# Sixteen small matmuls of zeros ahead of the first product of a decoder layer

**Trace summary.** How to read it: one execution, slowest core, us unless ns; L and a number is a source line. 1 busy time by engine, 2 the same in 40 slices (tenths; PEclk the granted TensorE clock), 3 DMA queues, 4 the chain that set the end, 5 groups by cost and what they waited for, 6 DMA issues and landing times.

```text
span 373.8 us, 6330 instructions; the slowest of 8 cores (372.3 to 373.8 us)
## 1 busy us (share of the span) xinstructions
PE 363.3 (97%) x2484; PEld 337.2 (90%) x2484; DVE 266.8 (71%) x410; ACT 215.4 (58%) x349; POOL 41.3 (11%) x68
## 2 busy tenths in 40 slices
PE   4999999999999999999999999999999999999994
PEld 3888888898999999999999999999999998888883
DVE  3594469588777786655799999988888887445321
ACT  4762695888355536545486668666566655434313
POOL 1002103200233350011322000000000000000001
PEclk9999999999999999999999999999999999999999
DMA  7999233355555516656454466665555554555302
GB/s 183 319 317 293 110 115 112 112 170 167 178 187 200 164 67 189 189 188 221 168 173 140 158 196 189 220 200 196 170 177 195 194 170 169 188 205 170 112 2 112
DMA packets 19326, 65.29 MB, mean 175 GB/s; under 512 B 2272, under 2 KB 3424, under 8 KB 19168
## 3 DMA queue, kind: packets, MB, share of 16 engines
q1 hardware_dynamic: 19152, 64.87, 53.4%
q10 hardware_dynamic: 144, 0.01, 0.0%
HBM read 63.82 MB, written 1.05 MB: 174 GB/s over the span
## 4 chain that ended last, share of the span: by engine, by line
PE 96%; DMA 1%; issue 1%; DVE 0%; ACT 0%; POOLq 0%; POOL 0%; ACTq 0%
PE ps L800 90%; PE ps L904 3%; PE ps L848 1%; DMA par<-scales 1%; PE ps L849 1%; PE ps L1003 0%; PE ps L824 0%; PE ps L863 0%; PE ps L861 0%; PE ps L830 0%; DVE scratch L742 0%; ACT w_hi L362 0%; POOLq L69 0%; POOL r_out L749 0%; PE ps L871 0%
## 5 line engine op out<-in xcount | busy, mean ns | idle before, releaser
L472 DVE TENSOR_TENSOR w_lo<-w_raw,w_hi 128x1024 fp32r<-128x1024 f32 x112 | 138.6, 1241 | 69.2 <-ACT w_hi L317 68.7
L317 ACT ACTIVATE w_hi<-w_raw 128x1024 fp32r<-128x1024 f32 x112 | 117.8, 1055 | 96.2 <-PE ps L800 93.9
L800 PE MATMUL ps<-operand_a,w_hi 128*128 128x258 f32 x768 | 138.4, 282 | 0.0
L800 PEld LDWEIGHTS ps<-operand_a,w_hi 128*128 128x128 f32 x768 | 119.0, 189 | 0.0
L800 PE MATMUL ps<-operand_a,w_lo 128*128 128x258 f32 x384 | 108.8, 283 | 0.0
L800 PE MATMUL ps<-operand_b,w_hi 128*128 128x258 f32 x448 | 82.2, 284 | 0.0
L800 PEld LDWEIGHTS ps<-operand_a,w_lo 128*128 128x128 f32 x384 | 72.5, 189 | 0.0
L800 PEld LDWEIGHTS ps<-operand_b,w_hi 128*128 128x128 f32 x448 | 69.3, 189 | 0.3
L800 PE MATMUL ps<-operand_b,w_lo 128*128 128x258 f32 x224 | 63.1, 282 | 0.0
L800 PE MATMUL ps<-w_hi,operand_c 128*128 128x512 f32 x176 | 55.7, 395 | 0.0
L800 PE MATMUL ps<-w_hi,operand_a 128*128 128x512 f32 x168 | 53.2, 395 | 0.0
(11 more groups left out here) (100 smaller groups left out, 301.5 us busy)
## 6 DMA issues: line engine op xcount, KB each, us to landing
w_raw<-weights SPq DMA_DIRECT2D x112, 512.0 KB, 3.4
x<-x_t SPq DMA_DIRECT2D x8, 192.0 KB, 7.7
w_raw<-weights SPq DMA_DIRECT2D x4, 256.0 KB, 5.3
row<-v_bias SPq DMA_DIRECT2D x1, 1024.0 KB, 9.2
out<-scratch SPq DMA_DIRECT2D x4, 256.0 KB, 2.2
b_s<-gate_bias SPq DMA_DIRECT2D x1, 516.0 KB, 10.3
row<-out_gain SPq DMA_DIRECT2D x1, 512.0 KB, 6.1
ws<-gate_w SPq DMA_DIRECT2D x1, 256.0 KB, 9.2
```

What stands on the lines that cost most here:

```text
L317: nc.scalar.activation(w_hi[:, p % SPLIT, :], w_raw[:, p % RAW, :], ACT.Copy).then_inc(w_hi_ready, 1)
L472: nc.vector.tensor_tensor(w_lo[:, p % SPLIT, :], w_raw[:, p % RAW, :], w_hi[:, p % SPLIT, :].bitcast(f32), ALU.subtract).then_inc(w_ready, 1)
L800: mm = nc.tensor.matmul(out_ap, left[l], right[r], start=first and n == 0, stop=last and n == 2)
```

**Old kernel.**

- time, median of 3 runs: 376.06 us (375.86 to 392.77)
- the profiled execution: 375.54 us
- its span, slowest core: 373.8 us (cores 372.3 to 373.8)
- mean granted TensorE clock: 0.996 to 0.999
- TensorE matmuls busy: 363.3 us (97%)
- VectorE, ScalarE busy: 266.8 us (71%), 215.4 us (58%)
- the chain that ended last: TensorE 96%, DMA 1%, issue 1%
- DMA in the first 35 us: 176 to 356 GB/s after the first 2 us

**Computes.**

```python
h = rms_norm(x, a_norm_g)
u, v = split(gelu(h @ w_in + b_in))
v = rms_norm(v, v_norm_g)                      # then mixed over the tokens of a chunk of 128
v = einsum('gts,bcsgd->bctgd', tril(w_s), v) + b_s
x = x + (u * v) @ w_out
z = causal_dwconv(rms_norm(x, ffn_norm_g) @ w_up, conv_w) + conv_b
g, w = split(z)
x = x + (silu(g) * w) @ w_down
out = rms_norm(x, final_norm_g)
```

**Modification.** VectorE sets a 32 by 128 tile to zero as its first instruction. TensorE waits for it and then issues sixteen float32 matmuls, 32 rows by 32 columns of weights with 128 columns passing, each into the same corner of PSUM bank 7, which nothing reads. Then comes `v_first(0, 0)` as before.

```diff
+    WARM_UP = 16
+    SMALL = 32
...
+        zeros = sb("zeros", [SMALL, P])
...
+        zeros_set = sem("zeros_set")
...
+            nc.vector.memset(zeros[:, :], 0.0).then_inc(zeros_set, 1)
             nc.vector.memset(ones[:, :], 1.0).then_inc(constants, 1)
...
+            pe.wait_ge(zeros_set, 1)
+            for _ in range(WARM_UP):
+                nc.tensor.matmul(ps[0:SMALL, NORM_BANKS[0], 0:P], zeros[:, 0:SMALL], zeros[:, :], start=True, stop=True)
```

**Effect.** Slower: a run takes 0.71% more time than it did.

The kernel with the sixteen corner matmuls takes 378.65 us, against 375.96 us for the kernel before beside it: 2.69 us more, a ratio of 1.0071 with a 95% interval of 1.0056 to 1.0086. The slow run of each kernel, 392.77 and 395.79 us (in the latter, cores 2 and 3 show a granted clock of 0.92), is left out of the ratio.

What follows compares the result with a forecast made beforehand. TensorE was taken to bound the kernel from its first product to the end. An earlier k = 2 was to gain the slowest core 0.4 to 1.3 us, taken as 0.5 us, giving 375.6 us, range 374.8 to 379.2.

Steps and rivals of the forecast that it cites:

- what bounds the start: TensorE, from its first product at 5.08 us: a microsecond won or lost before k = 2 stays in the time.
- the price of the matmuls: The added matmuls ahead of the first product: about 0.22 us each fast, 0.44 slow, sixteen 7.0 us if all slow.
- the step from the busy engine to the clock: Among the sixteen added matmuls: if small products raise the clock as large ones do, it rises at 4.8 to 7.1 us.
- that bracket: The predicted time of the clock's rise among the sixteen added matmuls, 4.8 to 7.1 us.
- The rival: Zeros on a 32 by 32 corner do not raise the clock; first product at about 8.1 us, 379.1 us; four in ten.
- The sum for the good case: If the clock rises among the sixteen, k = 2 starts earlier on the slowest core; the gain was taken as 0.5 us.
- The most that was thought possible: Upper end of the slowest core's gain, 1.3 us, as k = 2 cannot begin before its weights are split at 14.92 us.

**Why the prediction was wrong.**

**The outcome and its cause.** The kernel became 2.69 us slower (ratio 1.0071) because the sixteen corner matmuls hold TensorE until 8.1 us and do not raise its clock. The first product, whose operands are ready at about 5 us, starts 2.7 to 3.5 us later than before, at 8.07 us on all eight cores, and still begins at the slow pace of 0.45 us per matmul. Eight corner matmuls in place of sixteen end at 4.7 us, under the wait for the first operands, and gave 375.95 us, the time of before; sixteen on the whole array raised the clock and gave 375.39 us. So the loss is the engine's time, and it isn't repaid because of the corner.

**Right: what bounds the start.** The prediction took TensorE to be the path from its first product to the end, and so any delay ahead of the third panel of that product (k = 2, the first that isn't split by halves) to stay in the time. From k = 2 to the end of the span it is 357.5 us before and 357.8 us after, and the 2.78 us by which k = 2 starts later on the slowest core (16.29 to 19.07 us) answer to the 2.69 us of the time.

**Right: the price of the matmuls.** From a float32 product of 258 columns at the fast pace, it put one of 128 columns at 0.22 us, 0.44 at the slow pace, and sixteen at that pace at 7.0 us. They took 7.03 us.

**Wrong: the step from the busy engine to the clock.** The forecast of 375.6 us rested on the condition that the small matmuls raise the clock as the large ones do, with the rise among the sixteen at 4.8 to 7.1 us. It was left with six chances in ten (four went to its opposite) and no row to show it: in the trace before, only whole-array matmuls precede the rise of the pace. After the change the corner's 32 records start 0.21 us apart to the last, where whole-array ones come down to 0.11, and the pace doubles only about 3 to 6 us after the first whole-array product begins, as in the kernel before (3.2 to 6.1 us). With the whole array in place of the corner the pace doubles among the zeros, at about 4 us on one core and a little after 6 us on another, and the kernel takes 375.39 us, about what the forecast gave for that condition. With ones in place of zeros in the corner it takes 378.75 us, as with zeros. The early end of that bracket was also misread, which changed nothing in the outcome: on core 4 before, where the rise was put at 8.3 us, the last three matmuls up to there take 0.98 us, and three at the slow pace 1.28, so the pace doubled at about 7.9 us, 3.3 us after that core's product began, and the bracket would have begun at 4.4 us.

The Trainium skill, "TensorE: Matmul & The Clock Gate", section "Part 1: The HAM clock gate (the "warmup" mystery)", says that the slow clock is the default and that activity releases it, going by how busy the engine has been. By that rule read as busy time alone, the corner would have raised the clock; the trace of the corner disagrees, and the measurement decides (7.03 us of matmuls back to back, all slow, on each of the eight cores), and that of the whole array agrees. The Trainium skill, on the same page, "TensorE: Matmul & The Clock Gate", says in "Why this matters for your kernels" that a matmul with 32 rows takes as long as one with 128. The runs agree, for a corner that is narrower in its columns of weights as well: eight corner matmuls took 3.62 us, and eight on the whole array 3.78 us on cores where all of them were slow. So the small ones cost the full price and earned nothing here.

**The rival was priced nearly right.** The way to slower that the prediction named, a corner that raises nothing, was put at 379.1 us, with the first product at 8.1 us, three microseconds later. It started at 8.07 us and the time was 378.65 us; the sum had added the full three microseconds of a 5.08 us start, where k = 2 on the slowest core moved by 2.78. The prediction put that failure down to zeros on a corner; ones measured the same, so it is the corner.

**The sum for the good case** of 0.5 us came about with the whole-array zeros: 375.89 - 375.39. The most that was thought possible, 1.3 us (its own rows give 16.29 - 14.92 = 1.37), did not, with sixteen or with eight, as the slowest of eight cores decides: with eight whole-array matmuls one core still ran its first nine product matmuls slowly after 0.93 us of idleness and ended last, and another waited 0.58 us for the split weights of k = 2.

**Not settled.** Whether it is the rows, the columns of weights or both that the corner lacks was not tried. Nor was the idle 0.93 us of that one core taken away to see if it put off the rise. Another core of the same run stood idle for 1.05 us after eight whole-array matmuls and kept the fast pace, as its pace had doubled before it stopped (its eight took 3.48 us, against 3.78).

**What to carry to other kernels.**

Work put ahead of the first product to wake TensorE should use the whole array: here a corner cost the same time and did not raise the clock. Price it at the slow pace and compare its end with the arrival of the first operands; what runs beyond that delays a kernel that TensorE bounds, and only a faster pace afterwards can pay it back. Sixteen corner matmuls ended at 8.1 us and nothing was paid back, 2.7 us lost; sixteen on the whole array ended at 6.4 to 7.5 us, also late, and still won 0.5 us. Judge the gain on the slowest core: with whole-array zeros the cores raised their clocks at about 4 to a little over 6 us, and the one that is last sets the time.

**What was not expected of the hardware.**

TensorE was busy without a gap for 7.03 us and stayed at its slow level while only a 32 by 32 corner worked; with ones in place of zeros it was the same. With zeros on the whole array the pace doubled some 3 to 5 us after they began. And the granted clock read 1.00 in stretches where matmuls of 512 columns started 0.43 to 0.45 us apart on average, about twice their later 0.23: at the start of these traces the level of the clock is seen in the pace of the matmuls and not in that column.
